# Gate and up products of a SwiGLU block as one 512-column product per k-chunk and pass

### What does this kernel compute?

```python
SEQ, D_MODEL, FFN_DIM, N_EXPERTS, TOP_K, EXPERT_DIM = 512, 1024, 2816, 8, 2, 2048

def swiglu(h, w_gate, w_up, w_down):
    return (jax.nn.silu(h @ w_gate) * (h @ w_up)) @ w_down

def moe(h, router, w_gate, w_up, w_down):
    ...
    for e in range(N_EXPERTS):
        y = y + combine[:, e:e + 1] * swiglu(t, w_gate[e], w_up[e], w_down[e])
    return y.reshape(B, S, D)
```

### Which lines change?

The loop over the gate half and the up half is taken out. For each tile of tokens, each of the eight k-chunks and each of the three passes, one product of 512 columns (gate and up side by side) goes to the whole PSUM bank, in place of a product of 256 columns for gate and, after all chunks of gate, one for up. The products of the few remaining tokens, the down products and everything on the other engines stay as they are.

```diff
@@ step of a unit, TensorE @@
                         tok = slice(t * P, (t + 1) * P)
-                        for g in range(2):
-                            col = slice(g * FB, (g + 1) * FB)
-                            for k in range(KD):
-                                last = passes(PS[:, 4 + t, col], f_xh[:, k, tok], f_xl[:, k, tok],
-                                              f_hg[par][:, k, col], f_lg[par][:, k, col], k == 0, k == KD - 1)
+                        for k in range(KD):
+                            last = passes(PS[:, 4 + t, :], f_xh[:, k, tok], f_xl[:, k, tok],
+                                          f_hg[par][:, k, :], f_lg[par][:, k, :], k == 0, k == KD - 1)
                         last.then_inc(gu_done, two[0])
```

### What did one profiled run look like?

The page is one execution under the profiler, slowest core; times in us unless marked ns, Lnnn a source line. Parts: engine busy times, 40 slices in busy tenths (PEclk is TensorE's granted clock), DMA queues, the critical chain, the costliest instruction groups (busy, mean ns, idle before and its releaser), DMA issues.

```text
span 1751.2 us, 27084 instructions
## 1 busy us (share of the span) xinstructions
PE 1586.2 (91%) x10218; PEld 1262.6 (72%) x10219; DVE 1045.3 (60%) x1524; ACT 868.3 (50%) x1375; POOL 80.2 (5%) x70
## 2 busy tenths in 40 slices
PE   7999999999999999999896996969959898989991
PEld 3455448999899998654485775758849898989781
DVE  3355435444654545278435874757738787877774
ACT  2344404343444444257413655655637676766662
POOL 1000000000000000014301000000000100010000
PEclk9999999999999999978996998989979999999996
DMA  6200123545364440200014775656768898987764
GB/s 226 109 0 1 75 117 144 192 168 192 122 224 167 160 168 18 100 1 1 1 65 173 272 282 184 249 212 229 270 249 330 320 370 327 356 327 268 272 244 170
DMA packets 54952, 321.90 MB, mean 184 GB/s; under 512 B 7760, under 2 KB 8656, under 8 KB 21072
## 3 DMA queue, kind: packets, MB, share of 16 engines
q1 hardware_dynamic: 50112, 307.54, 46.9%
q0 software_dynamic: 4752, 13.11, 2.2%
HBM read 312.24 MB, written 12.58 MB: 185 GB/s over the span
## 4 chain that ended last, share of the span: by engine, by line
PE 82%; DVE 6%; issue 5%; ACT 3%; DMA 3%; ACTq 0%; SPq 0%; DVEq 0%; POOL 0%; POOLq 0%
PE PS L523 19%; PE PS L524 19%; PE PS L525 19%; PE PS L626 3%; PE PS L715 3%; PE PS L573 2%; PE PS L807 2%; PE PS L609 2%; PE PS L538 2%; PE PS L687 2%; DMA raw_gu<-in_moe_gu 2%; PE PS L660 2%; PE PS L792 1%; PE PS L793 1%; PE PS L837 1%
## 5 line engine op out<-in xcount | busy, mean ns | idle before, releaser
L523 PE MATMUL PS<-hi_gu,xT_hi 128*128 128x256 f32 x1728 | 501.0, 290 | 19.2 <-issue 19.2
L525 PE MATMUL PS<-hi_gu,xT_lo 128*128 128x256 f32 x1728 | 493.6, 286 | 0.0
L524 PE MATMUL PS<-lo_gu,xT_hi 128*128 128x256 f32 x1728 | 493.5, 286 | 0.0
L1221 DVE TENSOR_TENSOR lo_gu<-raw_gu,hi_gu 128x1024 fp32r<-128x1024 f32 x348 | 405.1, 1220 | 87.6 <-ACT hi_gu L916 86.5
L916 ACT ACTIVATE hi_gu<-raw_gu 128x1024 fp32r<-128x1024 f32 x348 | 341.9, 1051 | 31.1 <-DMA raw_gu<-in_moe_gu 26.2
L523 PEld LDWEIGHTS PS<-hi_gu,xT_hi 128*128 128x128 f32 x1728 | 336.7, 195 | 19.8 <-issue 19.7
L524 PEld LDWEIGHTS PS<-lo_gu,xT_hi 128*128 128x128 f32 x1728 | 336.8, 195 | 0.1
L525 PEld LDWEIGHTS PS<-hi_gu,xT_lo 128*128 128x128 f32 x1728 | 336.0, 194 | 0.0
L1221 DVE TENSOR_TENSOR lo_down<-raw_down,hi_down 128x1024 fp32r<-128x1024 f32 x172 | 205.2, 1219 | 102.5 <-ACT hi_down L916 102.5
L523 PE MATMUL PS<-hi_down,hT_hi 128*128 128x512 f32 x432 | 173.4, 401 | 6.4 <-DVE hT_lo L1221 6.4
L916 ACT ACTIVATE hi_down<-raw_down 128x1024 fp32r<-128x1024 f32 x172 | 175.1, 1051 | 2.9 <-DMA raw_down<-in_moe_down 2.2
(11 more groups left out here) (223 smaller groups left out, 1885.9 us busy)
## 6 DMA issues: line engine op xcount, KB each, us to landing
raw_gu<-in_moe_gu SPq DMA_DIRECT2D x130, 1024.0 KB, 6.7
raw_down<-in_moe_down SPq DMA_DIRECT2D x64, 1024.0 KB, 7.1
raw_gu<-in_ffn_gu SPq DMA_DIRECT2D x44, 1024.0 KB, 5.2
raw_down<-in_ffn_down SPq DMA_DIRECT2D x22, 1024.0 KB, 4.9
w_qkv<-in_swa_w_qkv SPq DMA_DIRECT2D x6, 1024.0 KB, 8.6
mla_wo<-in_mla_w_o SPq DMA_DIRECT2D x1, 4096.0 KB, 12.7
swa_wo<-in_swa_w_o SPq DMA_DIRECT2D x2, 2048.0 KB, 8.0
y<-expert_rows SPq DMA_DIRECT2D x4, 1024.0 KB, 9.5
```

The lines of the kernel that those rows point to most:

```text
L523: pe.matmul(dst, xh, wh, start=start, stop=False)
L524: pe.matmul(dst, xh, wl, start=False, stop=False)
L525: return pe.matmul(dst, xl, wh, start=False, stop=stop)
L1221: return tt(dst, src, hi.bitcast(F32), ALU.subtract)
```

### What were the times without the change?

| what | value |
|---|---|
| time, median of 3 (lowest to highest) | 1750.21 us (1749.55 to 1757.51) |
| span of the profiled execution | 1751.2 us |
| TensorE busy | 1586.2 us (91%), 10218 products |
| VectorE, ScalarE busy | 1045.3 us (60%), 868.3 us (50%) |
| products of 128x256 in gate and up | 1728 on each of the lines 523, 524, 525 |
| their mean duration by line | 290, 286, 286 ns |
| products of 128x512 in down | 432 on each of the three lines, 401, 391, 391 ns |
| share of the chain that ended last | PE 82%, DVE 6%, issue 5%, ACT 3%, DMA 3% |
| HBM | 185 GB/s over the span |

### What was expected?

TensorE was taken to set the pace: 2592 pairs at 13.1 ns give 34 us, less 2 to 3 us around the change of expert, leaving 31: 1750 - 31 = 1719 us, range 1713 to 1728.

### What happened to the run time?

The edit saved 3.5% of the run time.

The kernel after takes 1690.65 us (median of 4 runs, 1688.94 to 1692.70), the kernel before 1750.08 us in the same session. The ratio is 0.9651, with a 95% interval of 0.9632 to 0.9671: 59 us less, where 31 were forecast.

The account below looks back on a forecast made before the run.

Parts of the forecast that it names:

- What bounds the kernel: Dense, remainder-expert and one-tile steps: TensorE always busy at granted clock 1.00, so a shorter run of products shortens each step.
- The forecast's rival: Dense and expert steps: 512-column stream draws clock to 0.94, adding 57 us, less 34: about 1773 us; chance of slower 0.02.
- The price of a pair: Gate and up products: two of 256 columns take 0.240 us, one of 512 takes 0.227, 13.1 ns less a pair.
- The fear of the DMA queues and of VectorE in one-tile steps: One-tile steps: VectorE's 0.79 and 0.27 us waiting suffices; DMA would need about 379 GB/s, up to 4 us may stay.
- what is removed is a cost per product: Gate and up products: merging removes a cost per product, not columns; 2592 pairs at 13.1 ns give 34 us.
- 2 to 3 us around the change of expert: Change of expert: TensorE waits for others or runs below full clock, so 2 to 3 us come off the gain.
- this term of the forecast: Merged products: 13.8 us from 22 dense steps and 20.1 from 64 expert steps, 34 us, of which 31 were to arrive.

### Why was the prediction right in direction and wrong in size?

The forecast said that TensorE sets the pace, that two products of 256 columns cost 0.240 us and one of 512 costs 0.227, that 2592 such pairs are worth 34 us, and that 31 of them arrive: 1719 us. The kernel took 1690.65 us, 59 us less than before. The direction did not come by luck alone, for the products by themselves gave 20 to 23 us; the larger part came from a cause that the forecast did not name.

- **What bounds the kernel: right for the steady steps.** There TensorE was and is without a pause, at a granted clock of 1.00. The forecast's rival, that the unbroken stream of 512-column products draws the clock down, did not come about. Its price was also too low: 22 dense steps of 17.41 us (at about 271 to 661 us of the span) and 64 expert steps of 12.17 or 8.72 us are about 1050 us and not some 900, so 0.94 of the clock would have cost about 67 us and not 57.
- **The price of a pair: right.** Steps fell from 17.41 to 16.81 us (48 pairs), 12.17 to 11.89 and 8.72 to 8.42 (24 pairs each), 11.7 to 12.5 ns a pair against 13.1 forecast. Over all steps that is 32 us at most.
- **The fear of the DMA queues and of VectorE in one-tile steps: unfounded in the steady steps.** The queues rose from 365 to 378 GB/s and VectorE kept some 0.5 and 0.26 us of waiting in a step.
- **The step that failed: "what is removed is a cost per product".** The pairs do cost less, but the forecast put the length of the code at nothing. The change also removed instructions, by the built programs 384 of TensorE in the expert loop's two-tile body and 192 in each of the two others, and this was the main cause of the measured outcome. Before, TensorE stood still for 12.8 to 19.2 us at each of the three passages from an expert with a remainder to the next expert, with nothing awaited that the profile shows and instruction packets of 16 KB on queue 8. Those gaps and the like fell from 48.0 to 6.0 us, 42 us, and the packets from 64 to 28. With the products left at 256 columns and only the never-taken two-tile body left out of TensorE's loop, the kernel took 1713.93 us against 1754.47: 40.5 us for code alone, the largest part of the 59 us. With the products at 512 columns and never-executed code added in two places of the loop, it took 1810.25 us, with 132 us of such gaps and 96 packets; with such code in the two-tile body alone it took 1695.60 us and the gaps stayed away.
- **The 48 us of "issue" stood in the profile of before.** The forecast took off 2 to 3 us around the change of expert for what TensorE waits for there, and did not ask what the longest unexplained waits were, nor whether the change would touch them.
- **What the products gave by themselves.** From the kernel with products of 256 columns and no stalls (1713.93 us) to the kernel after (1690.65 us) there are 23 us. They ran in two sessions; by their ratios to the kernel before in each, 0.9764 and 0.9651, it is 20 us. Either is less than the 31 forecast and the 32 that the steady steps add up to, so this term of the forecast was too high as well. Part of the gain comes back as waits. While TensorE stood still, the expert's scattered and gathered rows were through before the next weights were asked for. In the kernel after, those transfers overlap: in the second expert gate and up weights asked for at 1047.57 us were first used by ScalarE at 1056.59, 9.0 us later, where before it was 1075.65 to 1080.57, 4.9 us. The second step of that expert took 17.66 us in place of 13.31. TensorE's waits for VectorE's two hidden blocks rose by 10.8 us in total. The order in time is read from the two traces; that the overlap is what delays the weights was not tried.
- **The sum.** In the traces, the expert phase (from its first transposes) fell from 807.7 to 759.8 us, by 47.9: 42.1 us from three gaps (46.4 to 4.2 us between starts), 18.6 us from 64 steps, less 12.8 that came back. This 12.8 is a net figure. Behind each of the three gaps of before TensorE worked at half of its clock for about 4 us (granted clock 0.50 in 11.9 us in all), where the kernel after had 1.00 behind the same passages; by an estimate from these stretches the stalls cost some 6 us more in this way, and the waits that came back are that much larger. The part ahead of it fell by 12.4 us, near to the 13.2 of the dense steps.
- **With the 512-column products in the dense feed-forward alone, the kernel took 1749.25 us**, only 5 us less than before, since 8.4 of the 10.9 us won there were lost again in the unchanged experts. Why is open.

The Trainium skill, "Runtime: NRT & Kernel Launch", section on instruction fetch mechanics, states that code comes in 16 KiB blocks of 256 instructions, that TensorE holds 128 KiB or 2048 instructions, and that a taken branch to a target outside its window stalls for a fetch. The packet size in the trace is this 16 KB (1.05 MB in 64), and the stalls at the jumps are there. The page also speaks of a window of two pages; by the trace TensorE holds more than that, as the loop of about 1,600 instructions, over six such blocks, goes round with one packet in 610 us. Here the measurement decides. Of the loops tried, those of about 1,310, 1,600 and 2,050 instructions did not stall and those of about 2,370 and 2,440 did, on either side of the page's 2048; but in the loop of about 2,370 the passes through the one-tile body did not stall, so the length of the loop alone does not tell which passes do.

### What carries over to other kernels?

Before pricing a change by what it executes, look at unexplained waits ("issue") of the limiting engine at jumps and loop ends and lay the instruction queue's packets beside them; if they coincide, the code of the loop, executed or not, may be a cost of its own. A wider product, a shorter body or a rare case moved out of the loop all shorten the loop's code (the first was tried here), and leaving out a body that is never taken shows in one run what that is worth (40.5 us here, against 20 to 23 for the wider products by themselves). When a stall goes, expect some of it back as other waits: here 12.8 us net.

### What did the runs show of the hardware?

- Never-executed code costs time: 12.8 to 25.5 us of TensorE at a passage, with 5 to 7 instruction packets of 16 KB. Of two kernels that execute the same 7626 products, one took 1695.60 us and the other, with 192 more never-executed products in its loop and one more branch for each expert, 1810.25. Packets alone are no stall: 4 came from 1066 to 1110 us of the kernel before without a wait.
- What matters is not the loop's length alone. In the kernel before, the same loop of about 2,370 instructions stalls after remainder experts and goes round the one-tile experts, which skip over two bodies, with no instruction packet from 1305 to 1612 us. Loops of about 1,310, 1,600 and 2,050 instructions did not stall, those of about 2,370 and 2,440 did. What decides it stays open. One account, not shown, is that TensorE keeps the last few 16 KB pieces it fetched and a pass must touch no more than that; worked out ahead of the run with code added in two places it foretold no stall for the one-tile experts, and all of them stalled.
- At the full clock the starts of these fp32r products stand 0.120 us apart for 256 columns and 0.227 us for 512. From these two points, as an estimate, a column costs 0.42 ns and each product another 13 ns.
- After a gap of 12.8 to 19.2 us TensorE worked at granted clock 0.50 for about 4 us before it had 1.00 again.
